# State-space front: the memory's preparation moved behind the first tile's transposes

## The diff under test

In `s5_order` the memory's rows and norm become steps of the first tile, behind its transposes; its scaling (`memmul`) stands behind the first tile's products. Keys and values begin one tile later, and the last pair (`xv` 6 and 7) stands between the output transposes of tile 6 and the outputs of tile 7. The shift of the normalized rows on ScalarE is split: row 0 ahead of the tiles, rows 1, 2 to 3 and 4 to 7 between the first tile's steps, and TensorE's transposes wait for their own row alone. The making of the tables starts at unit 7 instead of 8, and the products that keep TensorE awake ahead of the first `tb` go from 13 to 5.

```diff
@@ -152,16 +152,36 @@
     for i in range(-2, S5_TILES + 1):
         if 0 <= i - 1:
             yield "yb", i - 1
-        if 0 <= i + 1 < S5_TILES:
+        if i == -1:
+            for step in (("fi0", 0), ("fb", 0), ("shift", 2), ("memsq", 0), ("mm0", 0), ("fi1", 0), ("memsum", 0), ("shift", 4), ("mm1", 0), ("memmul", 0)):
+                yield step
+        elif 0 <= i + 1 < S5_TILES:
             for step in ("fi0", "fb", "mm0", "fi1"):
                 yield step, i + 1
-            yield from MEMORY[2 * i + 2:2 * i + 4]
+            yield from MEMORY[2 * i:2 * i + 2]
             yield "mm1", i + 1
+        if i == S5_TILES - 1:
+            yield from MEMORY[2 * i:2 * i + 2]
         if 0 <= i < S5_TILES:
             yield "y", i
         if i + 2 < S5_TILES:
             for step in ("ta", "fa", "tb"):
                 yield step, i + 2
+        if i == -2:
+            yield "shift", 1
+            for n in range(4):
+                yield "memin", n
+
+
+def s5_tickets():
+
+    for step, i in s5_order():
+        if step in ("memin", "memsum"):
+            yield f"{step}0_{i}", 1, ((2 + i % 2) if step == "memin" else 7,)
+        elif (step, i) in MEMORY:
+            yield f"{step}0_{i}", 1, (6 + i % 2,)
+        elif step in S5_BANKS:
+            yield f"s5_{step}{i}", len(S5_BANKS[step]), S5_BANKS[step]
 
 
 RET_SKEW, RET_GROUPS = 4, (4 * H_R + 4) // 2
@@ -507,11 +527,8 @@
     ("ada1_2", 2),
     ("mlp0", 7 * UNITS0),
     ("norm_l1a", 2),
-    *[(f"memin0_{n}", 1) for n in range(4)],
     ("ada1_3", 2),
-    ("memsum0_0", 1),
-    *[(f"{step}0_{i}", 1, (6 + i % 2,)) if (step, i) in MEMORY else (f"s5_{step}{i}", len(S5_BANKS[step]), S5_BANKS[step])
-      for step, i in s5_order()],
+    *s5_tickets(),
     ("ada1_4", 2),
     ("glu", 16),
     ("norm_l1b", 1),
@@ -894,8 +911,8 @@
             w = P * (tiles.stop - tiles.start)
             drained(act.activation(probT[:, n % 2, tiles, :], pair_of(t)[:, 0:w].rearrange("p (t n) -> p t n", n=P), ACT.Copy), t)
 
-        def norm_shift(act, tag, tbs, h, shift):
-            for k in range(KD):
+        def norm_shift(act, tag, tbs, h, shift, rows=range(KD)):
+            for k in rows:
                 for s, (lo, hi) in enumerate(tbs):
                     act.wait_ge(S(f"{tag}_mul"), k * len(tbs) + s + 1)
                     act.activation(h[:, k, lo:hi], h[:, k, lo:hi], ACT.Identity, bias=shift(k, s))\
@@ -1377,7 +1394,7 @@
         prm_rows = at(20160, 256).rearrange("p (d x) -> p d x", d=2)
         dt_rows = at(20416, 4, slice(64, 96)).rearrange("p (d x) -> p d x", d=2)
         S5_LOADS = 2 * (2 + 4 + 2 + 1) + 2
-        S5_FROM, S5_PREP = 8, 2
+        S5_FROM, S5_PREP = 7, 2
 
         def s5_F_of(x):
             return x.rearrange("p (d c r x) -> p d c r x", d=2, c=2, r=4)
@@ -1814,13 +1831,13 @@
                     pool.wait_ge(S("s5_prep"), 1)
                     pool_step(pool, pool.memset(made_tab[:, 0, :, :, 0:1], 1.0))
                     pool_step(pool, pool.memset(made_tab[:, 1, :, :, 0:1], 0.0))
-                if u >= S5_FROM and part == 0:
+                if 0 <= i < S5_TILES and part == 0:
                     if i > 0:
                         pool.wait_ge(S("s5_spilled"), 16 * i)
                     pool.memset(small[:, 13:14], 0.0).then_inc(S("s5_made"), 1)
                 if u + 1 < UNITS0:
                     mlp0_weight_sums(pool, u + 1)
-                if u < S5_FROM:
+                if not 0 <= i < S5_TILES:
                     continue
                 if part == 0:
                     for c in range(2):
@@ -2121,18 +2138,16 @@
                     drained(act.activation(xv_tok[2][:, n % 4 // 2, c:c + 256], bank[:, 0:256], ACT.Copy), t)
 
             norm_roots(act, "l1a", TBS)
-            for n in range(4):
-                memory("memin", n)
-            memory("memsq", 0)
             ada_keep(act, ticket0["ada1_3"], ada1_rows[3])
-            norm_shift(act, "l1a", TBS, hT, shift_of(1, 0))
-            memory("memsum", 0)
-            act.wait_ge(S("l1a_ready"), 2 * KD)
+            norm_shift(act, "l1a", TBS, hT, shift_of(1, 0), rows=(0,))
             for step, i in s5_order():
-                if (step, i) in MEMORY:
+                if step[0:3] == "mem" or (step, i) in MEMORY:
                     memory(step, i)
                     continue
-                t0 = ticket0[f"s5_{step}{i}"]
+                if step == "shift":
+                    norm_shift(act, "l1a", TBS, hT, shift_of(1, 0), rows={1: (1,), 2: (2, 3), 4: range(4, KD)}[i])
+                    continue
+                t0 = ticket0.get(f"s5_{step}{i}")
                 if step == "ta":
                     ut = s5_utok.rearrange("p (g t h) -> p t g h", g=8, t=8)
                     for n in range(2):
@@ -2715,6 +2730,8 @@
                     add_squares(dve, "l1a", "l1a_sq", hT, 0, NT, rows=((), (1,), (2, 3), (4,), (5,))[g])
                 elif S5_PREP <= u < S5_FROM:
                     preparation(5 * (u - S5_PREP) + g)
+                    if (u, g) == (S5_FROM - 1, 4):
+                        preparation(5 * (S5_FROM - S5_PREP))
                 elif u >= S5_FROM and (u - S5_FROM) % 3 < 2 and g % 2 == 0:
                     i, x = (u - S5_FROM) // 3, 3 * ((u - S5_FROM) % 3) + g // 2
                     m, c = x // 2, x % 2
@@ -2732,13 +2749,17 @@
 
             rev = lambda ap, lo, hi: ap[:, :, hi - 1:(lo - 1 if lo else None):-1]
             norm_gains(dve, 1, gain1[1], "norm1_g", 1)
-            norm_scale(dve, "l1a", xT, TBS, hT, lambda k, s: gain1[1][:, k, s:s + 1])
-            ada_columns(dve, ticket0["ada1_3"] + 1, 1, 3)
-            emptied(dve, ticket0["memsum0_0"])
-            dve_step(dve, dve.reciprocal(rstd_mem, rstd_mem))
-            for k in range(KD):
-                dve.scalar_tensor_tensor(mem_h[:, k, :], memT[:, k, :], col("norm_mem_w_2", k), rstd_mem, ALU.mult, ALU.mult)\
-                   .then_inc(S("mem_mul"), 1)
+            norm_scale(dve, "l1a", xT, TBS, hT, lambda k, s: gain1[1][:, k, s:s + 1],
+                       between=lambda: ada_columns(dve, ticket0["ada1_3"] + 1, 1, 3))
+
+            def memory_scale():
+
+                emptied(dve, ticket0["memsum0_0"])
+                dve_step(dve, dve.reciprocal(rstd_mem, rstd_mem))
+                for k in range(KD):
+                    dve.scalar_tensor_tensor(mem_h[:, k, :], memT[:, k, :], col("norm_mem_w_2", k), rstd_mem, ALU.mult, ALU.mult)\
+                       .then_inc(S("mem_mul"), 1)
+
             def s5_scan(i, d):
 
                 t0 = ticket0[f"s5_fi{d}{i}"]
@@ -2810,6 +2831,8 @@
                     s5_inside(i, int(step[2]))
                 elif step == "yb":
                     s5_output(i)
+                elif step == "memmul":
+                    memory_scale()
             dve.memset(at(18432, 1024), 0.0).then_inc(S("lru_zero"), 1)
             ada_columns(dve, ticket0["ada1_4"] + 1, 1, 4)
             norm_gains(dve, 1, gain2[1], "norm2_g", 4)
@@ -3484,18 +3507,16 @@
 
             mlp0_products(pe)
             norm_sums(pe, "l1a", TBS, hT)
-            for n in range(4):
-                memory("memin", n)
             ada1_products(pe, 3)
-            memory("memsum", 0)
-            for k in range(KD):
-                pe.wait_ge(S("l1a_ready"), 2 * k + 2)
             for step, i in s5_order():
-                if (step, i) in MEMORY:
+                if step in ("memin", "memsum") or (step, i) in MEMORY:
                     memory(step, i)
+                    continue
+                if step not in S5_BANKS:
                     continue
                 t0 = ticket0[f"s5_{step}{i}"]
                 if step == "ta":
+                    pe.wait_ge(S("l1a_ready"), 2 * i + 2)
                     tok = hT[:, i, :].rearrange("p (c t) -> p t c", t=8)
                     for n in range(2):
                         bank = claim(pe, t0 + n)
@@ -3504,7 +3525,7 @@
                         fill(last, t0 + n)
                 elif step == "tb":
                     if i == 0:
-                        stay_awake(pe, t0, 13)
+                        stay_awake(pe, t0, 5)
                     for n in range(2):
                         emptied(pe, ticket0[f"s5_ta{i}"] + n)
                     for n in range(2):
```

## The program it belongs to

```python
def s5_scan(u, a_bar, b_bar, c_mat, x0):            # first block, second layer
    ub = u.reshape(b, n, S5_CHUNK, S5_GROUPS, S5_GROUP).swapaxes(0, 1)
    def step(x, u_blk):
        bu = jnp.einsum('btgh,gph->btgp', u_blk.astype(jnp.complex64), b_bar)
        bu = bu.at[:, 0].add(a_bar * x)
        a = jnp.broadcast_to(a_bar, bu.shape)
        _, xs = lax.associative_scan(_affine_compose, (a, bu), axis=1)
        y = jnp.einsum('btgp,ghp->btgh', xs, c_mat).real
        return xs[:, -1], y
...
def s5_out(y, u, d_skip, w_glu, dtype):
    y = (y + d_skip.astype(jnp.float32).reshape(S5_GROUPS, S5_GROUP) * u).reshape(b, t, D_MODEL)
    z = jax.nn.gelu(y).astype(dtype) @ w_glu
    za, zb = jnp.split(z, 2, axis=-1)
    return za * jax.nn.sigmoid(zb)
...
def memory_cross_attention(h, mem_n, wq, wkv, wo):  # second block; mem_n = rmsnorm(mem)
    kv = (mem_n @ wkv).reshape(bsz, m, 2, XA_HEADS, XA_DH)
...
```

## The kernel as it stood

| | before |
|---|---|
| median of 3 runs | 3776.34 us (3775.23 to 3783.88) |
| profiled execution, its time / its span | 3784.23 us / 3782.4 us |
| TensorE, VectorE, ScalarE, GpSimd busy | 87%, 60%, 26%, 34% |
| mean granted TensorE clock | 0.939 |
| the memory on TensorE: transposes of its rows / their sum | 3.46 us / 3.62 us |
| the memory on VectorE: reciprocal / scaling | 1.75 us / 3.26 us |
| transposes of tile 6 start / of tile 7 start | 1431.4 / 1457.2 |

### Its profile

The page is one execution under the profiler, slowest core; times in us unless marked ns, Lnnn a source line. Parts: engine busy times, 40 slices in busy tenths (PEclk is TensorE's granted clock), DMA queues, the critical chain, the costliest instruction groups (busy, mean ns, idle before and its releaser), DMA issues.

```text
span 3782.4 us, 47036 instructions
## 1 busy us (share of the span) xinstructions
PE 3296.7 (87%) x17543; PEld 2151.8 (57%) x17543; DVE 2260.4 (60%) x4907; ACT 981.4 (26%) x2214; POOL 1302.1 (34%) x1396
## 2 busy tenths in 40 slices
PE   7999999999999898999989999997778897565555
PEld 4565545555555687888888887764455543111111
DVE  3344373787788786111552367678887436776764
ACT  4352043311201322100542210135431322213212
POOL 1001103147878100000000046655667663333432
PEclk9999999999999999999999999999889999778776
DMA  5469288678889645796313389998879999999998
GB/s 187 156 218 324 93 268 245 199 234 283 289 279 302 228 164 185 246 381 216 139 45 134 112 321 413 413 394 307 305 273 393 410 387 421 421 421 393 421 421 343
DMA packets 358205, 1076.71 MB, mean 285 GB/s; under 512 B 23160, under 2 KB 140356, under 8 KB 313060
## 3 DMA queue, kind: packets, MB, share of 16 engines
q0 software_dynamic: 115120, 565.16, 37.7%
q1 hardware_dynamic: 209168, 474.48, 36.3%
q10 hardware_dynamic: 33700, 34.18, 2.8%
HBM read 1045.43 MB, written 236.98 MB: 339 GB/s over the span
## 4 chain that ended last, share of the span: by engine, by line
PE 62%; DVE 14%; DMA 14%; ACT 5%; issue 3%; POOL 3%; SPq 0%; DVEq 0%; ACTq 0%; POOLq 0%
PE bank L1209 15%; PE bank L3649 8%; PE bank L1008 5%; PE bank L3875 4%; DMA ring<-expert_rows,arena 4%; DMA arena<-expert_rows,arena 4%; PE bank L3616 3%; DVE ring L3157 3%; DMA arena<-in_peer_v,arena 3%; PE bank L1089 3%; PE bank L3448 2%; PE bank L3579 1%; POOL ring L1862 1%; DVE arena L3157 1%; POOL arena L1904 1%
## 5 line engine op out<-in xcount | busy, mean ns | idle before, releaser
L3875 PE MATMUL bank<-arena 64*64 64x512 f32 x2520 | 397.0, 706 | 150.6 <-ACT arena L2387 119.2
L3649 PE MATMUL bank<-hT,ring 128*128 128x256 f32 x1536 | 357.5, 391 | 17.5 <-DVE hT L2873 15.0
L3875 PE MATMUL bank<-ring,arena 64*64 64x512 f32 x1256 | 239.9, 797 | 138.1 <-ACT arena L2387 135.7
L1862 POOL DMA_INDIRECT ring<-in_peer_u,arena x256 | 281.7, 1100 | 200.3 <-DVE ring L3157 89.2
L3649 PEld LDWEIGHTS bank<-hT,ring 128*128 128x128 f32 x1536 | 295.4, 195 | 81.9 <-issue 32.5
L1904 POOL DMA_INDIRECT arena<-in_peer_v,arena x240 | 274.3, 1143 | 167.0 <-issue 62.0
L3157 DVE SCALAR_TENSOR_TENSOR ring<-ring,xT 128x1024 f32<-128x1024 f32 x256 | 309.3, 1221 | 30.5 <-DMA ring<-in_peer_u,arena 28.7
L3875 PEld LDWEIGHTS bank<-arena 64*64 64x64 f32 x2520 | 98.8, 150 | 365.1 <-ACT arena L2387 175.1
L2387 ACT ACTIVATE arena<-arena,rstd 128x64 f32<-128x64 f32 x472 | 141.4, 339 | 425.8 <-DVE rstd L3203 419.0
L3157 DVE SCALAR_TENSOR_TENSOR ring<-ring,bank 128x1024 f32<-128x1024 f32 x141 | 171.9, 1221 | 103.8 <-DMA ring<-expert_rows,arena 102.0
L3875 PEld LDWEIGHTS bank<-ring,arena 64*64 64x64 f32 x1256 | 56.6, 163 | 284.8 <-ACT arena L2387 215.6
(11 more groups left out here) (672 smaller groups left out, 6556.7 us busy)
## 6 DMA issues: line engine op xcount, KB each, us to landing
expert_rows<-in_peer_u SPq DMA_DIRECT2D x32, 2048.0 KB, 18.1
expert_rows<-in_peer_v SPq DMA_DIRECT2D x32, 2048.0 KB, 20.8
ring<-in_ada_w SPq DMA_DIRECT2D x24, 2048.0 KB, 12.9
late_weights<-in_mlp_w SPq DMA_DIRECT2D x32, 1024.0 KB, 8.9
ring<-in_mlp_w SPq DMA_DIRECT2D x16, 2048.0 KB, 17.4
ring<-late_weights SPq DMA_DIRECT2D x32, 1024.0 KB, 8.2
ring<-weights_kept SPq DMA_DIRECT2D x32, 1024.0 KB, 8.4
ring<-in_mlp_w ACTq DMA_DIRECT2D x29, 1024.0 KB, 9.9
```

The source lines that it names most:

```text
L1862: pool.indirect_dma_start(u_row[u % ERING], None, I["peer_u_2"][0], bass.IndirectOffsetOnAxis(idxs[:, u // EXPERTS, u % EXPERTS:u % EXPERT ...
L3649: last = pe.matmul(bank[:, first:first + HALF], w[:, k, c:c + P], y, start=(k == 0), stop=(k == KD - 1))
L3875: last = pe.matmul(banks[2 * r + n][QUADS[r if y == 0 else 1 - r], :], diag[QUADS[r], (v + y) % V_SLOTS, :], v_part(v + y)[QUADS[r], 512 * ...
```

## A guess before measuring

TensorE, full from tile 1, then the store-load-product chain were taken to bound it: less 6, plus 7.2 and a 0.4 us copy, store 11 us later, everything behind it 11 to 12; predicted 3787 us, range 3775 to 3794.

## Timing with the edit

The kernel needs nearly the same time, 0.16% more.

The changed kernel takes 3785.44 us (median of 20 runs), the kernel before 3778.81 us (20 runs). The ratio is 1.0016, with a 95% interval of 1.0010 to 1.0023: a small loss, clear of the noise and within 0.3%. The profiled execution took 3781.22 us (span 3779.4 us, mean granted TensorE clock 0.940).

A forecast was written before the change was run, and what follows sets the result against it.

The forecast's parts named there:

- The first transposes start 13.3 us sooner: Front of the state-space stage: row 0 is normalized at about 1264.7, so first transposes can start near 1265.2, 13.3 us sooner.
- About 6 us of that are left from tile 2 on: Tiles 2 to 6: about 6 us of gain left after memory transposes (about 2 us) and VectorE's memory scaling (5.0 us).
- The last pair costs 7.2 us behind tile 6's output transposes: Tail of the tiles: the last memory pair runs after tile 6's output transposes, adding 7.2 us before the store.
- The store is issued 11 us later, and everything behind it by 11 to 12 us: Key/value store near 1486.4 instead of 1475.1; via the weights' load, conditioning product near 1509 instead of 1497.5.
- It ends faster if the store does not hold the product and the front's 13 us survive: Faster case at the conditioning product: about 3768 us; faster by over 0.3% was given 0.10.
- The early tables change nothing: Tables made earlier: they only make the tile loads ready sooner, and these are not waited for; no size given.

## Afterwards

### Why the prediction was right

The main cause of the loss: the last two of the sixteen key and value steps moved from ahead of tile 6's outputs to behind their transposes, and the store of keys and values, the load of the conditioning weights and the product that waits for them went with them. With that pair alone put back the kernel took 3776.2 us, ratio 0.9994 to the kernel before, where the change took 1.0016; TensorE's idle time ahead of the product fell from 11.89 to 4.66 us, with 4.27 before the change. In the other direction, the kernel before with its last pair alone moved there took 3794.1 us, ratio 1.0047, and its idle time grew to 13.26 us.

**The first transposes start 13.3 us sooner.** Right. Counted from the first product of the norm's sums, just ahead of the stage, they start 13.7 us sooner (12.6 us behind it instead of 26.4). Before, they waited for the last of the sixteen shifts on ScalarE, which stood behind the memory's rows; now row 0's shift is done 11.9 us behind the sums, and by the profile the last 0.7 us are a wait for VectorE's columns of the conditioning product.

**About 6 us of that are left from tile 2 on.** Right within a microsecond or so: 7.1 us at tile 2's transposes. The prediction took off about 2 us for the memory's transposes ahead of the first scan and 5.0 us for VectorE's reciprocal and scaling of the memory between two scans. The total is nearly that, 6.4 us, all of it in tile 1 (33.2 us from its transposes to tile 2's instead of 26.8), where TensorE ran into waits for VectorE of 3.03, 0.60 and 2.41 us instead of one of 1.36. But its parts differ. With the scaling left out tile 1 took 30.0 us and the two shorter waits were gone, so the scaling costs 3.1 us and not 5.0. The longest wait stayed. By the trace it belongs to the memory's transposes: VectorE begins with tile 0 1.9 us later behind the tile's own transposes (11.5 instead of 9.6 us), and the wait grew by 1.7 us; no run moved the transposes alone. The last 1.6 us the prediction didn't have: behind this wait the granted clock was 0.54, and the next products took 3.61 us instead of 2.06. So one term was too large and one was missing, and that the sum came out is in part luck. The Trainium skill ("TensorE: Matmul & The Clock Gate", Part 1: The HAM clock gate) has it that TensorE's clock is halved by default and that activity releases it; the trace agrees, with 0.54 right behind this wait and 1.00 in the busy tail of the tiles.

**The last pair costs 7.2 us behind tile 6's output transposes.** Right, and it is the point of the whole change: from tile 6's output transposes to tile 7's took 16.1 us instead of 8.4. Inside a tile such a pair is free. Between the products of a tile TensorE must wait for VectorE's work on it, and the pair's 7.2 us lie in that wait: a tile takes 25.7 us with two steps, and one with none took 26.7, with TensorE waiting 5.38 us and slower products behind it. With one step it took 24.1 us, and with three 29.2 to 29.5, so a third step is paid in full. In the kernel before with its last pair moved behind tile 6's output transposes, the stretch that lost the pair did not get shorter either (0.3 us longer). So the pair that went to the tail was paid in full, with 0.56 us of waiting for ScalarE's copy behind it. (Tile 0 lost its pair too and stayed as long, 23.2 us for 23.0, but it took in 5.9 us of the memory's transposes and sum, and shows nothing on this.) By tile 7's output transposes all of the 13.7 us were spent (240.7 us behind the norm's sums, 240.4 before).

**The store is issued 11 us later, and everything behind it by 11 to 12 us.** The mechanism was right; this is the term that was mis-sized. The store came 10.0 us later, since 7.4 us of the front's gain were left at tile 6's output transposes and not 6. The chain behind it, from the store's issue to the product's start, was taken from before as 22.5 us (8.1 to the load's issue, 14.4 to the product), and measured 20.3 (6.9 and 13.4). The product itself took 5.51 us instead of 6.54, at a granted clock of 0.65 instead of 0.55. So the first gated product moved by 7.2 us, not 11 to 12, and the time by 6.6 us between the medians. That 3785.4 us came so near the forecast 3787 is in part luck: 20 runs put the base 2.5 us above the three runs that were known, and the forecast step of 10.7 us was 4 us too large. Why the store was shorter stays open. That the store is a link of the chain was tested by itself: with seven eighths of it sent ahead the last part took 2.0 us instead of 6.9, the idle time fell from 11.89 to 7.86 us, the first gated product started 3.8 us sooner, and the kernel took 3782.2 us (ratio 1.0010).

**It ends faster if the store does not hold the product and the front's 13 us survive.** Neither held; the 3768 us named for it stood without a sum. Where the store was early enough (three steps a tile in the changed kernel), the idle time vanished and the product started right behind the tiles, but those had grown by 7.6 us, ScalarE, busy with the last tile's outputs, held TensorE 2.5 us longer behind the product, and the kernel took 3782.2 us, ratio 1.0008. No run kept both the front's gain and the early store. The gain itself is real: the kernel before with its last pair as late as after the change, but with the old front, reached the first gated product 11.1 us behind the changed kernel, 1.9 us of which are a later start of that one execution.

**The early tables change nothing.** As far as the trace goes, right: the tile's loads were issued 2.5 us ahead of the norm's sums instead of 3.7 us behind them, and the first transposes of a table ran right behind those of the tile, without a wait. Whether the earlier transposes would have waited for tables made as late as before was not tried, nor were the fewer products that keep TensorE awake tried alone.

### What to carry to other kernels

Work that runs in another engine's shadow is free only there. Before moving it, look at what the place that it leaves does without it (here the last tile stayed as long) and what the place that it goes to pays (here its full length).

Follow moved work to its last user, also through DMA: a store that waits for the moved step, a load that waits for the store, a product that waits for the load. If a gap already stands at the end of such a chain (4.27 us here), the chain has no slack, and a delay at its head goes through to its end (here 10.0 us at the store, 7.2 us at the first gated product).

A start that comes sooner is worth what is left of it at the next place where another engine sets the pace; read the gain there, and not at the start.

### What was not expected

A tile of this stage without memory steps is no shorter than one with two: 26.7 us against 25.7, because TensorE then waits 5.38 us for VectorE and returns at a granted clock of 0.50 (3.79 us for products of 2.06).

The same 2 MB store took 8.1 us from its issue to the next load's issue before and 6.9 us after; an eighth of it took 2.0 us. It took 8.3 us in the changed kernel with the last pair put back and 8.2 us in the kernel before with the last pair moved late, so its place in the order doesn't decide it; the cause is not known.

The weights are not the last thing that the end of the stage can wait for: with them there in time, 13.4 us still lie between the last output transposes and the first gated product, which is ScalarE's work on the last tile's outputs (5.0 us of it in one group) and what follows it.
